# Layer norms: where x is written, and how many tiles one mean subtraction takes

## The diff under test

In norms 1 to 9 `x` is written by VectorE with a TENSOR_SCALAR (multiply by a column, add a column), while ScalarE writes `a_hi` alone. The mean is subtracted from 1, 2, 2 and 3 tiles by one instruction each, with `mu` broadcast over the tiles: 1 and 2 tiles ahead of the reciprocal, 2 more after the first multiply, 3 more after the third. In the tenth norm VectorE writes `x` of the even tiles and ScalarE that of the odd ones, each with a semaphore of its own.

```diff
--- before.py
+++ after.py
@@ -235,6 +235,7 @@
         std_ready = sem("std_ready")
         normed = sem("normed")
         x_ready = sem("x_ready")
+        x_odd = sem("x_odd")
 
         rope_arg = sem("rope_arg")
         rope_tab = sem("rope_tab")
@@ -342,7 +343,10 @@
                 load(u)
 
             for n in range(KD):
-                sp.wait_ge(x_ready, 9 * KD + n + 1)
+                if n % 2:
+                    sp.wait_ge(x_odd, n // 2 + 1)
+                else:
+                    sp.wait_ge(x_ready, 9 * KD + n // 2 + 1)
                 sp.dma_start(out[n * P:(n + 1) * P, :], x[:, n, TOK]).then_inc(out_done, 16)
             sp.wait_ge(out_done, 16 * KD)
 
@@ -390,9 +394,11 @@
                 nc.scalar.activation(var[:, cols], var[:, cols], ACT.Sqrt).then_inc(std_ready, 1)
                 for n in range(KD):
                     act.wait_ge(normed, KD * k + n + 1)
-                    nc.scalar.activation(x[:, n, cols], y[:, n, cols], ACT.Identity, scale=pcol("ln_g", KD * k + n),
-                                         bias=pcol("ln_b", KD * k + n)).then_inc(x_ready, 1)
-                    if k < 9:
+                    if k == 9:
+                        if n % 2:
+                            nc.scalar.activation(x[:, n, cols], y[:, n, cols], ACT.Identity, scale=pcol("ln_g", KD * k + n),
+                                                 bias=pcol("ln_b", KD * k + n)).then_inc(x_odd, 1)
+                    else:
 
                         nc.scalar.activation(a_hi[:, n, cols], y[:, n, cols], ACT.Identity, scale=pcol("ln_g", KD * k + n),
                                              bias=pcol("ln_b", KD * k + n)).then_inc(x_hi_ready, 1)
@@ -778,24 +784,34 @@
                                                     ALU.mult, ALU.subtract))
                 nc.vector.tensor_scalar(var[:, cw], var[:, cw], 0.0, EPS, ALU.max, ALU.add).then_inc(var_ready, 1)
 
-                def less_mean(n):
+                def less_mean(n0, n1):
                     steps[0] += 1
-                    nc.vector.tensor_tensor(y[:, n, cw], y[:, n, cw], mu[:, cw], ALU.subtract).then_inc(dve_step, 1)
+                    tiles = y[:, n0:n1, cw]
+                    nc.vector.tensor_tensor(tiles, tiles, mu[:, cw].rearrange("p (a t) -> p a t", a=1).to_broadcast([P, n1 - n0, n_cols]),
+                                            ALU.subtract).then_inc(dve_step, 1)
+                    return steps[0]
 
                 dve.wait_ge(mean_ready, k + 1)
-                less_mean(0)
-                less_mean(1)
+                lessened = [less_mean(0, 1), less_mean(1, 3)]
+                lessened += [lessened[1]]
                 dve.wait_ge(std_ready, k + 1)
                 link(nc.vector.reciprocal(var[:, cw], var[:, cw]))
                 for n in range(KD + 1):
                     if n < KD:
-                        dve.wait_ge(dve_step, steps[0] - min(1, KD - 1 - n))
+                        dve.wait_ge(dve_step, lessened[n])
                         nc.vector.tensor_tensor(y[:, n, cw], y[:, n, cw], var[:, cw], ALU.mult).then_inc(normed, 1)
-                    if n + 2 < KD:
-                        less_mean(n + 2)
+                    if n == 0:
+                        lessened += [less_mean(3, 5)] * 2
+                    if n == 2:
+                        lessened += [less_mean(5, 8)] * 3
+                    if n < KD and (k < 9 or n % 2 == 0):
+                        dve.wait_ge(normed, KD * k + n + 1)
+                        nc.vector.tensor_scalar(x[:, n, cw], y[:, n, cw], pcol("ln_g", KD * k + n), pcol("ln_b", KD * k + n),
+                                                ALU.mult, ALU.add).then_inc(x_ready, 1)
                     if n >= 1 and k < 9:
                         m = n - 1
                         dve.wait_ge(x_hi_ready, X_SPLIT[split] + m + 1)
+                        dve.wait_ge(x_ready, KD * k + m + 1)
                         nc.vector.tensor_tensor(a_lo[:, m, cw], x[:, m, cw], a_hi[:, m, cw].bitcast(F32),
                                                 ALU.subtract).then_inc(x_split, 1)
 
```

## The program it belongs to

```python
def layer_norm(x, g, b):
    xf = x.astype(jnp.float32)
    mu = jnp.mean(xf, -1, keepdims=True)
    var = jnp.mean(jnp.square(xf - mu), -1, keepdims=True)
    return ((xf - mu) * lax.rsqrt(var + EPS) * g + b).astype(x.dtype)

# first block, for each of 2 layers
    x = layer_norm(DN_ALPHA * x + m, ln1_g[i], ln1_b[i])
    x = layer_norm(DN_ALPHA * x + conv_ffn(x, ...), ln2_g[i], ln2_b[i])
    x = x + sigmoid(x @ ple_w_gate[i] + ple_b_gate[i]) * (p[i] @ ple_w_proj[i])
# second block, for each of 2 layers (272 tokens until the last norms of its first layer)
    h = layer_norm_2(DEEPNORM_ALPHA * h + 0.5 * swiglu(h, ...), ...)
    h = layer_norm_2(DEEPNORM_ALPHA * h + mix, ...)
    h = layer_norm_2(DEEPNORM_ALPHA * h + 0.5 * swiglu(h, ...), ...)
```

## Where the time went without the edit

| what | value |
|---|---|
| time, median of 3 runs | 1927.98 us (1923.22 to 1931.29) |
| the profiled execution's own time | 1931.34 us |
| its span in the profile | 1929.2 us |
| TensorE busy (PE) | 1875.6 us, 97% |
| VectorE busy (DVE) | 1148.7 us, 60% |
| ScalarE busy (ACT) | 988.4 us, 51% |
| chain that ended last | PE 88%, DVE 7%, ACT 3% |
| `w_lo` subtraction on DVE (L755), 128x1024 | x557, mean 1248 ns |

### Profiler output for the unedited kernel

How to read it: one execution, slowest core, us unless ns; L and a number is a source line. 1 busy time by engine, 2 the same in 40 slices (tenths; PEclk the granted TensorE clock), 3 DMA queues, 4 the chain that set the end, 5 groups by cost and what they waited for, 6 DMA issues and landing times.

```text
span 1929.2 us, 33651 instructions
## 1 busy us (share of the span) xinstructions
PE 1875.6 (97%) x14586; PEld 1808.6 (94%) x14586; DVE 1148.7 (60%) x1761; ACT 988.4 (51%) x1564; POOL 90.9 (5%) x88
## 2 busy tenths in 40 slices
PE   8989999999989999999999999999999999999997
PEld 8778999998989999999999999999999998599997
DVE  6555798655368885755546665545455545356554
ACT  5555666466346664654435454434454435255433
POOL 0001100100020001000010020001000010020001
PEclk9999999999999999999999999999999999599999
DMA  5333455544424555455554445554455553026552
GB/s 189 109 110 99 159 186 186 187 154 153 143 80 156 186 186 186 153 168 175 173 178 139 153 153 175 175 175 132 160 168 186 186 187 114 0 94 204 185 186 86
DMA packets 85043, 297.79 MB, mean 154 GB/s; under 512 B 10496, under 2 KB 13440, under 8 KB 84896
## 3 DMA queue, kind: packets, MB, share of 16 engines
q1 hardware_dynamic: 82400, 294.16, 46.5%
q10 hardware_dynamic: 2496, 1.49, 0.3%
HBM read 294.57 MB, written 1.05 MB: 153 GB/s over the span
## 4 chain that ended last, share of the span: by engine, by line
PE 88%; DVE 7%; ACT 3%; DMA 1%; POOL 1%; issue 1%; ACTq 0%; DVEq 0%; POOLq 0%
PE ps L1170 27%; PE ps L1172 27%; PE ps L1171 26%; PE ps L1218 1%; DVE w_lo L755 1%; DVE var L789 1%; PE ps L1580 1%; PE ps L1315 1%; PE ps L1577 1%; POOL acc L734 1%; ACT x L393 1%; DMA icol<-pos 1%; ACT a_hi L397 1%; PE ps L1295 1%; ACT w_hi L354 1%
## 5 line engine op out<-in xcount | busy, mean ns | idle before, releaser
L755 DVE TENSOR_TENSOR w_lo<-raw,w_hi 128x1024 fp32r<-128x1024 f32 x557 | 690.5, 1248 | 420.9 <-ACT w_hi L354 295.5
L354 ACT ACTIVATE w_hi<-raw 128x1024 fp32r<-128x1024 f32 x557 | 580.8, 1051 | 185.7 <-DMA raw<-stream 162.1
L1170 PE MATMUL ps<-a_hi,w_hi 128*128 128x256 f32 (+1 forms) x2336 | 662.7, 284 | 10.6 <-DVE a_lo L952 3.9
L1172 PE MATMUL ps<-a_hi,w_lo 128*128 128x256 f32 (+1 forms) x2336 | 663.2, 284 | 0.0
L1171 PE MATMUL ps<-a_lo,w_hi 128*128 128x256 f32 (+1 forms) x2336 | 662.6, 284 | 0.0
L1170 PEld LDWEIGHTS ps<-a_hi,w_hi 128*128 128x128 f32 x2336 | 441.8, 189 | 13.1 <-DVE w_lo L755 7.0
L1172 PEld LDWEIGHTS ps<-a_hi,w_lo 128*128 128x128 f32 x2336 | 442.1, 189 | 0.0
L1171 PEld LDWEIGHTS ps<-a_lo,w_hi 128*128 128x128 f32 x2336 | 439.8, 188 | 0.0
L1170 PE MATMUL ps<-h_hi,w_hi 128*128 128x256 f32 (+1 forms) x1376 | 389.0, 283 | 7.0 <-DVE h_lo L1100 3.6
L1172 PE MATMUL ps<-h_hi,w_lo 128*128 128x256 f32 (+1 forms) x1376 | 389.2, 283 | 0.0
L1171 PE MATMUL ps<-h_lo,w_hi 128*128 128x256 f32 (+1 forms) x1376 | 388.8, 283 | 0.0
(11 more groups left out here) (217 smaller groups left out, 1615.9 us busy)
## 6 DMA issues: line engine op xcount, KB each, us to landing
raw<-stream SPq DMA_DIRECT2D x557, 512.0 KB, 3.4
x<-xT SPq DMA_DIRECT2D x1, 1024.0 KB, 7.0
out<-x SPq DMA_DIRECT2D x8, 128.0 KB, 1.7
work<-pT ACTq DMA_DIRECT2D x2, 256.0 KB, 2.7
par<-params ACTq DMA_DIRECT2D x1, 283.5 KB, 4.6
tmp<-causal ACTq DMA_DIRECT2D x1, 208.0 KB, 2.4
con<-consts ACTq DMA_DIRECT2D x1, 194.5 KB, 6.3
tmp<-pos ACTq DMA_DIRECT2D x1, 128.0 KB, 14.9
```

The costliest lines, as they stand in the source:

```text
L354: nc.scalar.activation(w_hi[:, u % SLOTS, :], raw[:, u % SLOTS, :], ACT.Copy).then_inc(w_hi_ready, 1)
L755: nc.vector.tensor_tensor(w_lo[:, u % SLOTS, :], raw[:, u % SLOTS, :], w_hi[:, u % SLOTS, :].bitcast(F32), ALU.subtract).then_inc(w_lo_rea ...
L1170: nc.tensor.matmul(dst, wh, xh, start=first, stop=False, skip_group_check=True)
L1172: return nc.tensor.matmul(dst, wl, xh, start=False, stop=last, skip_group_check=True)
```

## Measured

Change in run time: +0.94%.

The changed kernel takes 1948.91 us (median of six runs, 1943.32 to 1953.0) against 1929.64 us for six runs of the kernel before (1923.22 to 1935.48). The ratio is 1.0094, with a 95% interval of 1.0065 to 1.0124. It is slower, by 19 us between the medians; the forecast was 14 us. The profiled execution itself took 1953.0 us, with a span of 1951.2 us.

The account below looks back on a forecast made before the run. The prediction took TensorE (97% busy) to bound the kernel. About 1.4 us per opening, 13 us for nine, and about 0.8 us in the last norm made 14 us slower: 1941 us, range 1934 to 1946.

Parts of the forecast that it names:

- ScalarE's relief buys nothing: At the openings: the change takes about 0.5 us per tile off ScalarE, which held the first `a_lo` back only 0.15 us.
- The reciprocal 0.27 us later: Ahead of the first `a_lo`: three tiles' early means instead of two delay the reciprocal by 0.27 us.
- First tile 0.67 us later, then a stall of 0.77 us: Each opening: reciprocal 0.27 us later, about 0.4 us net more before first `a_lo`; TensorE then stalls near 0.77 us.
- Later tiles take 1.06 us on VectorE, level with TensorE: After an opening's second tile: VectorE takes 1.06 us per tile, the same as TensorE.
- the row that it was sized by: Price of `x`: one column operand over 272 columns, 0.355 us; less 0.08 us overlap, some 0.27 us.
- The tenth norm, 0.8 us: In the last norm, VectorE's larger sum delays the final `x` by about 0.8 us.

## Looking back

### Why the prediction was right in direction and too small

The changed kernel is slower because VectorE's instructions ahead of each `a_lo` grew, and TensorE waits for these in all nine openings: 15.2 us there, and 1.2 us behind the tenth norm, together 16.3 of the 19 us between the medians. The forecast said 1941 us, in a range of 1934 to 1946; 1948.9 us lies above it.

- **ScalarE's relief buys nothing: right.** It lost 32 us of work. Before, the first `a_lo` waited 0.15 us for it; in the changed kernel no `a_lo` waits for it, and the time rose all the same.
- **The reciprocal 0.27 us later: right.** With the grouped means alone, from the first mean to the reciprocal are 0.94 us against 0.67.
- **First tile 0.67 us later, then a stall of 0.77 us: near.** Over the nine norms the first tile starts 0.72 to 0.78 us later, and the second loses another 0.63 to 0.67 us. Together 12.5 us, where the forecast had 13; the two errors have opposite signs, so the sum came nearer than its terms by luck.
- **"Later tiles take 1.06 us on VectorE, level with TensorE": this step failed.** They take 1.12 us (from one `a_lo` to the next in the first norm's opening), because an `x` keeps VectorE for 0.33 us and not 0.27. TensorE needs 1.06 us a tile, so six further tiles of each opening lose another 0.2 to 0.4 us together, 2.7 us for nine norms, where the forecast had nothing. An `x` has two column operands; the row that it was sized by had one. In the changed kernel a TENSOR_SCALAR of 256 columns takes 0.29 us with two immediates, 0.35 us with one column and 0.41 us with two; over 272 columns one with a single column takes 0.36 us.
- **The tenth norm, 0.8 us: measured 1.2 us.** The same 0.06 us for each of its four `x` on VectorE would account for 0.24 of the 0.4 us missing, an estimate; the rest stays open.
- **What was left out: the granted clock outside the norms.** Some 3 us of the 19 are not in the norms' instructions. In three profiles of the unaltered change the stretch from the eighth opening to the ninth norm's statistics, the attention stage, is 3.9, 4.1 and 7.1 us longer than in the kernel before. Its instructions are the same; more of them ran at 1.2 GHz. Runs of the same mean granted clock show what is left without it: at 0.982 the kernel before took 1929.3 to 1933.9 us (twelve runs, mean 1930.7) and the change 1947.5, 1946.0 and 1945.4 us, 16 us more, which is the norms' sum. At 0.980 nine runs before average 1935.5 us and four of the change 1950.0, 14.5 us more; at 0.992 two runs before took 1915.5 and 1915.8 us and one of the change 1931.8, 16 us more.

The failed step alone doesn't put the time outside the range. The forecast's own sum, 14 us on 1928 us, gives 1942; with the norms as measured, 16.3 us, it would have been 1944 us. The median of the kernel before, over six runs, is 1.7 us above that of the three it started from, and the 3 us outside the norms do the rest.

The lines behind the price of `x`, from the changed kernel: busy us and mean ns stand behind the bar. L849 has one column operand, L809 is `x` with two; L785 (durations: least, median, most) has two immediates.

```profile
L809 DVE TENSOR_SCALAR x<-y,par 128x256 f32<-128x256 f32 x52 | 21.4, 411 | 1.4
L849 DVE TENSOR_SCALAR tmp<-tmp,cols 128x256 f32<-128x256 f32 x16 | 5.6, 347 | 0.0
```

```profile
L785 DVE TENSOR_SCALAR var<-var x10: 293/294/301, 213.9 to 1939.7; 128x256 f32<-128x256 f32 x7, 128x272 f32<-128x272 f32 x3
```

Three stretches around the attention, at the same place in both programs (15 us later in the second), the kernel before first: busy us of each engine with instruction counts, then the mean granted clock, third from last.

```profile
1609.00:1640.00 31.00, 28.77 (x186) 24.63 (x185) 12.06 (x16) 13.64 (x24) 0.00 (x0) 0.84 0.43 143
1640.00:1660.00 20.00, 20.00 (x52) 10.47 (x53) 6.53 (x23) 4.92 (x18) 0.00 (x0) 0.50 0.00 0
1660.00:1710.00 50.00, 49.07 (x236) 34.87 (x237) 17.65 (x46) 16.37 (x44) 3.23 (x5) 0.75 0.09 32
```

```profile
1624.00:1655.00 31.00, 28.77 (x191) 25.15 (x191) 14.55 (x24) 14.42 (x27) 0.00 (x0) 0.90 0.41 144
1655.00:1675.00 20.00, 20.00 (x58) 10.89 (x57) 7.02 (x23) 5.93 (x22) 0.00 (x0) 0.59 0.00 0
1675.00:1725.00 50.00, 49.07 (x188) 33.47 (x188) 13.95 (x36) 12.10 (x33) 0.00 (x0) 0.58 0.01 1
```

In the first two stretches the changed kernel's clock is the higher one (0.90 against 0.84, 0.59 against 0.50); in the last 50 us the mean clock is 0.58 against 0.75, and 188 matmuls run there against 236. Whether the change causes this is open. In the change with more filler the stage is 4.1 us longer too, with `x` on VectorE alone 1.1 us longer, with the grouped means alone 0.3 us shorter; with the tenth norm's change alone, up to there the kernel before, it was 8 us faster than before, so it also moves without the change. Over 22 runs of the change the mean granted clock averages 0.9813, over 40 runs of the kernel before 0.9827. At the 9 us that went with 0.004 in the kernel before (1926.8 us at 0.984, 1935.5 us at 0.980) this difference is worth some 3 us, an estimate; but single runs of either kernel lie between 0.975 and 0.992, so it may be chance. No run delayed the attention stage without changing the norms, which would have told it apart.

Which part of the change costs what: `x` on VectorE alone took 1942.9 us, and its norms were 13.2 us longer; the grouped means alone took 1935.4 us, and theirs were 6.4 us longer. The ratio of the latter's times, 1.0008 (0.9992 to 1.0024), allows 4.6 us at most, but at the same mean granted clock of 0.982 its runs are 6.0 us longer. The two parts overlap: with both, fewer means stand between the later tiles. Filling TensorE's wait ahead of the openings with more filler matmuls left the openings 15.2 us longer, as without it.

On the price of `x`: the Trainium skill, in "VectorE: DVE Perf Modes" (the perf-mode tier table), says that a fp32 `tensor_scalar` in SBUF runs at twice the rate of a `tensor_tensor`. The trace agrees for what a column adds: from 256 to 272 columns the `x` grew by 9 ns (411 to 420) and a two-tensor instruction by 16 (418 to 434). But at this width `x` took as long as a two-tensor instruction, 411 against 418 ns. The same page of the Trainium skill, in "The DRAIN you can't avoid", says of eight copies in a row that a semaphore after each costs nothing extra. Here the measurement differs for an instruction that waits for the one right before it: an `x` starts 0.46 us after its own multiply, where independent neighbours are 0.34 us apart.

### What to carry to other kernels

Moving work from a busy engine to one that is 60% busy is not free if the second engine feeds TensorE tile by tile at that point: compare its time per tile with TensorE's there (1.12 and 1.33 us against 1.06 here), and count every instruction ahead of the first delivery. Grouping several tiles into one instruction saves only 0.07 us for each instruction dropped and puts all of its time ahead of the next delivery. Size a small instruction by a row with the same kind and number of operands: here each column operand added 0.06 us to an instruction of 0.3 to 0.4 us, and VectorE spent it on every tile.

### What the runs showed that was not expected

Two column operands made a 256-column TENSOR_SCALAR 0.12 us longer than two immediates (0.41 and 0.29 us, with one column 0.35), so that it was no cheaper than a TENSOR_TENSOR (0.42 us).

In three of 27 openings of the unaltered change (three profiles) the granted clock fell to 1.2 GHz for a few microseconds after TensorE had stood still for 1.1 or 1.4 us and again for 0.5 us, and the opening took some 1.3 us more; in the other 24 waits of the same kind, 0.9 to 1.4 us, were followed by no fall. In the nine openings with more filler, and in the 36 of the kernel before and of the three with a part of the change, none fell.

Across the kernel before's own runs, 0.004 of mean granted clock went with 9 us: about 1926.8 us at 0.984 and 1935.5 us at 0.980.
